# Two of the eight adaLN blocks of the second norm formed as rows on TensorE, the other VectorE blocks spread over six jobs

## What was changed

Blocks 6 and 7 of the eight are loaded into two buffers of their own (`ada_w3`), ahead of the output projection, and are formed as rows on TensorE behind job 4: `cond`, spread to 32 columns, is the stationary operand, and the eight blocks of 128 inputs go round four column groups of 32. ScalarE copies the bank of both blocks to SBUF, and behind job 6 TensorE turns the rows into columns of `pb` (`mix_columns`). Blocks 2 to 5 stay with VectorE, ahead of the evictions of jobs 0, 2, 3 and 5 instead of 0 to 3, so four of the jobs 0 to 5 have one where six had. Their partition sums move with them.

```diff
+MIX_ROWS = 2
+MIX_SUMS = ADA_MIX - MIX_ROWS
+MIX_AT = {0: 2, 2: 3, 3: 4, 5: 5}
...
+        ada_w3 = [at(f"ada_w3{i}", 121.25 + 8 * i, [P, KD, ADA]) for i in range(2)]
+        mix_pair = at("mix_pair", 52, [P, 2 * ADA])
...
+                if n == J_GLU + 4:
+                    sp_e.wait_ge(o_mm, 4)
+                    for i in range(MIX_ROWS):
+                        sp_e.dma_start(ada_w3[i][:, :, :], t["ada_w"][0, ADA0 + ADA_IN + MIX_SUMS + i]).then_inc(ada_in, 16)
-                if J_OUT + 4 <= n < J_OUT + KD:
+                if J_OUT + 4 <= n < J_OUT + MIX_SUMS:
                     mix_load(n - J_OUT)
...
+                    if first == J_OUT and j == 4:
+                        a.wait_ge(ada_row_mm, HALF0 + ADA_IN + 1)
+                        nc.scalar.activation(mix_pair[:, :], bank[1], ACT.Copy).then_inc(ada_row_ev, 1)
...
-                    if first == J_OUT and j < KD - 2:
-                        mix_step(2 + j)
+                    if first == J_OUT and j in MIX_AT:
+                        mix_step(MIX_AT[j])
...
+            def mix_rows():
+
+                pe.wait_ge(ada_in, 16 * (ADA_IN + MIX_ROWS))
+                for s in range(MIX_ROWS):
+                    for k in range(KD):
+                        rows = slice(32 * (k % 4), 32 * (k % 4) + 32)
+                        ins = mm(bank[1][rows, ADA * s:ADA * s + ADA], cond[:, k:k + 1].broadcast_to([P, 32]), ada_w3[s][:, k, :], start=(k < 4), stop=(k >= 4))
+                ins.then_inc(ada_row_mm, 1)
+
+            def mix_columns():
+
+                pe.wait_ge(ada_row_ev, HALF0 + ADA_IN + 1)
+                for s in range(MIX_ROWS):
+                    for b in range(ADA // P):
+                        c = ADA // P * (ADA0 + ADA_IN + MIX_SUMS + s) + b
+                        ins = mm(pb[:, c:c + 1], mix_pair[:, ADA * s + P * b:ADA * s + P * b + P], quarter[:, 0:1], start=True, stop=True)
+                ins.then_inc(ada_red, MIX_ROWS)
...
-                if 1 <= k < KD - 1:
-                    mix_sum(1 + k)
+                if k - 1 in MIX_AT:
+                    mix_sum(MIX_AT[k - 1])
+                if k == 4:
+                    mix_rows()
+                if k == 6:
+                    mix_columns()
```

## What the kernel has to compute

```python
cond = jax.nn.silu(c)
for layer in range(DEPTH):                                   # DEPTH = 2, D_MODEL = 1024
    mod = cond @ ada_w[layer] + ada_b[layer]                 # (1024) @ (1024, 6144)
    sh_m, sc_m, g_m, sh_f, sc_f, g_f = jnp.split(mod, 6, axis=-1)
    h = _modulate(_rms_norm(x, norm_mix_g[layer]), sh_m, sc_m)
    y = _mixer_ab(h, ...) if layer % 2 == 0 else _mixer_cd(h, ...)   # ends in a 1024x1024 projection
    x = x + g_m[:, None, :] * y
    h = _modulate(_rms_norm(x, norm_ffn_g[layer]), sh_f, sc_f)
    x = x + g_f[:, None, :] * _channel_mixer(h, ...)
```

## Where the time went without the edit

| what | value |
|---|---|
| time, median of 3 runs | 900.46 us (898.51 to 976.04) |
| profiled execution's own time | 897.16 us |
| its span, slowest core (core 0) | 895.4 us |
| spans of the eight cores | 888.4 to 895.4 us |
| PE busy | 853.3 us (95%) |
| DVE busy | 542.0 us (61%) |
| ACT busy | 322.1 us (36%) |
| chain that ended last: PE | 86% of the span |
| chain that ended last: DVE, DMA | 6%, 3% |

### One profiled run, no edit

One profiled execution on the slowest core, in us unless ns is written; L12 is line 12 of the kernel. 1 busy time (PEld: TensorE's weight loads), 2 busy tenths in 40 slices (PEclk: granted clock), 3 DMA queues, 4 the chain that ended last, 5 costly groups with the idle time before them and its releaser, 6 DMA issues.

```text
span 895.4 us, 17410 instructions; the slowest of 8 cores (888.4 to 895.4 us)
## 1 busy us (share of the span) xinstructions
PE 853.3 (95%) x7248; PEld 712.9 (80%) x7248; DVE 542.0 (61%) x1004; ACT 322.1 (36%) x540; POOL 197.2 (22%) x337
## 2 busy tenths in 40 slices
PE   4899999889999979999999999999999999989998
PEld 3677877556777867888888888888888899988998
DVE  1789758697166857877777747777763222344520
ACT  4366334477735226433341124444432211220000
POOL 4800078888400222111110001111111400000000
PEclk9799999999998998999999999999999999999999
DMA  9953322466324743555564544555543594989940
GB/s 284 321 142 100 113 86 68 130 151 156 118 79 137 242 145 131 188 211 212 212 238 170 226 164 142 188 188 188 206 140 115 194 285 144 328 268 318 325 152 21
DMA packets 44670, 161.76 MB, mean 181 GB/s; under 512 B 6160, under 2 KB 10672, under 8 KB 38192
## 3 DMA queue, kind: packets, MB, share of 16 engines
q1 hardware_dynamic: 44400, 160.05, 54.2%
q10 hardware_dynamic: 192, 0.61, 0.2%
HBM read 158.11 MB, written 0.43 MB: 177 GB/s over the span
## 4 chain that ended last, share of the span: by engine, by line
PE 86%; DVE 6%; DMA 3%; issue 3%; ACT 2%; SPq 0%; DVEq 0%; ACTq 0%
PE pj L1422 50%; PE pj L1409 8%; PE pa L1409 4%; PE pb L1409 4%; PE pj L1440 3%; PE pj L1731 2%; DMA ada_w<-in_ada_w 2%; PE pn L1645 2%; PE pj L1820 1%; PE pb L1447 1%; DVE w_lo L976 1%; DVE ada_acc L987 1%; DMA xT<-in_x 1%; PE pn L1592 1%; PE pj L1657 1%
## 5 line engine op out<-in xcount | busy, mean ns | idle before, releaser
L672 ACT ACTIVATE w_hi<-w_raw 128x1024 fp32r<-128x1024 f32 (+2 forms) x88 | 96.5, 1098 | 266.1 <-PE pj L1422 259.3
L1422 PE MATMUL pj<-h_hi,w_hi 128*128 128x512 f32 x448 | 177.6, 396 | 1.2 <-ACT gpad L913 1.2
L1422 PE MATMUL pj<-h_hi,w_lo 128*128 128x512 f32 x448 | 174.7, 390 | 0.0
L1422 PE MATMUL pj<-h_lo,w_hi 128*128 128x512 f32 x448 | 174.5, 389 | 0.0
L976 DVE TENSOR_TENSOR w_lo<-w_raw,w_hi 128x1024 fp32r<-128x1024 f32 (+2 forms) x88 | 112.8, 1283 | 87.3 <-ACT w_hi L672 87.0
L987 DVE SCALAR_TENSOR_TENSOR ada_acc<-ada_w,cond,ada_acc 128x256 f32<-128x256 f32 x216 | 111.2, 582 | 0.0
L1422 PEld LDWEIGHTS pj<-h_hi,w_hi 128*128 128x128 f32 x448 | 84.2, 188 | 22.3 <-issue 4.1
L1422 PEld LDWEIGHTS pj<-h_hi,w_lo 128*128 128x128 f32 x448 | 84.1, 188 | 18.3
L1422 PEld LDWEIGHTS pj<-h_lo,w_hi 128*128 128x128 f32 x448 | 84.2, 188 | 16.7
L646 POOL TENSOR_TENSOR hid_lo<-hidf,hid_hi 128x512 fp32r<-128x512 f32 x22 | 29.0, 1320 | 284.6 <-ACT hid_hi L918 284.6
L1422 PE MATMUL pj<-hid_hi,w_hi 128*128 128x512 f32 x176 | 70.2, 399 | 0.0
(11 more groups left out here) (328 smaller groups left out, 1481.1 us busy)
## 6 DMA issues: line engine op xcount, KB each, us to landing
ada_w<-in_ada_w SPq DMA_DIRECT2D x40, 1024.0 KB, 6.1
w_raw<-in_ffn_w_gate SPq DMA_DIRECT2D x24, 512.0 KB, 3.5
w_raw<-in_ffn_w_up SPq DMA_DIRECT2D x24, 512.0 KB, 3.9
w_raw<-in_ffn_w_down SPq DMA_DIRECT2D x16, 704.0 KB, 4.1
ring<-in_ffn_w_gate SPq DMA_DIRECT2D x17, 512.0 KB, 7.9
ring<-in_ffn_w_up SPq DMA_DIRECT2D x17, 512.0 KB, 8.5
ada<-in_ada_w SPq DMA_DIRECT2D x8, 1024.0 KB, 24.1
w_raw<-in_ab_w_in SPq DMA_DIRECT2D x16, 512.0 KB, 4.1
```

The source lines that it names most:

```text
L672: nc.scalar.activation(w_hi[u][:, 0:k, :], w_raw[u][:, 0:k, :], ACT.Copy).then_inc(w_hi_ready, 1)
L1422: ins = mm(acc[u], w[u][:, j, :], x(j), start=(i == 0 and p == 0), stop=(i == k - 1 and p == 2))
```

## Forecast, written ahead of the run

TensorE was taken to set the pace in the output projection: 3.0 us of added work less 2.3 us removed made 0.7 us more, counted as noise beside 900 us. The forecast was 900.5 us, range 896 to 904.5.

## On the chip

The edit cost 0.71% of the run time.

| what | before | after |
|---|---|---|
| time, median | 900.46 us | 907.47 us |
| ratio, 95% interval | 1 | 1.0071 (1.0051 to 1.0092) |
| profiled execution's own time | 897.16 us | 904.7 us |
| span of the slowest core | 895.4 us (core 0) | 902.9 us (core 4) |
| spans of the eight cores | 888.4 to 895.4 us | 889.7 to 902.9 us |

What follows compares the result with a forecast made beforehand.

Steps and rivals of the forecast that it cites:

- The step that failed: Output projection: the two early loads have some 30 us, so neither should be waited for; no time was added for them.
- The sum: TensorE's path in the output projection: 3.0 us coming on less 2.3 us leaving, or 0.7 us more.
- The rival: Output projection: w_lo wait not returned, job 1 delayed a microsecond or so by 2 MB; 903.5 us, no own chance given.
- rows and columns: TensorE, output projection: two blocks as rows add 2.0 us, the turn into columns about 1.0 us, together 3.0 us.
- two sums: TensorE, output projection: two partition sums of about 0.5 us each leave its path.
- the 1.28 us wait for w_lo: TensorE ahead of the output projection's last job: this wait goes, since VectorE has one block fewer in jobs 1 and 4.
- there was little to win: VectorE in the output projection: just about fast enough, so most of what the change takes from it was hidden already.

## Afterwards

### Why the prediction was wrong

The prediction was 900.5 us, 896 to 904.5, no change; measured were 907.47 us, slower by 0.71% (0.51 to 0.92).

**The main cause.** The change puts 2 MB of loads between the weights of output projection jobs 0 and 1, when 2 MB are on their way already. The weights of job 1 land late (10.0 us after their issue on core 0), ScalarE and VectorE wait for them ahead of the last step of the gating product, and so job 0, not job 1, stalls: TensorE waits 2.2 to 5.1 us on the eight cores for mixa_lo, the low part of the gated S5 output and an operand of job 0, where it had waited 0.35 us. With these two loads moved behind the weights of jobs 2 and 3, and all else of the change kept, the kernel took 901.44 us, ratio 1.0006 (0.9989 to 1.0024). With the early loads alone, added to the kernel before, the stretch from the S5 output to the channel mixer grew by 4.3 and 5.7 us in two measurements, of the change's 7.5.

**The step that failed.** The sum put the two early loads at nothing, since they "have some 30 us, so neither should be waited for". That is true of the loads themselves: TensorE never waited for the two blocks. But what counts is who queues behind them. From the first matmul of job 0 to the last eviction the median of the eight cores was 47.5 us before, 54.4 and 55.4 us in two measurements of the change, and 49.3 us with the two loads later. So the term put at nothing was 5.1 to 6.2 us. The trace of before held the numbers. On core 0, busy times by stretch (the last three columns are granted clock, DMA share and GB/s), then VectorE and ScalarE at the weights of the last gating block and of job 1:

```profile
263.00:266.00 3.00, 1.57 (x6) 0.65 (x4) 1.75 (x2) 1.18 (x2) 0.00 (x0) 1.00 0.88 259
266.00:270.00 4.00, 3.22 (x10) 2.75 (x11) 1.38 (x2) 1.59 (x2) 0.00 (x0) 0.61 1.03 303
270.00:274.00 4.00, 4.00 (x12) 3.09 (x11) 1.38 (x2) 1.64 (x3) 0.00 (x0) 0.54 0.81 259
```

```profile
274.81 0.69 DVE L976 TENSOR_TENSOR w_lo<-w_raw,w_hi 128x512 fp32r<-128x512 f32 x1 [1.68 <-ACT w_hi L672]
280.40 1.05 ACT L672 ACTIVATE w_hi<-w_raw 128x1024 fp32r<-128x1024 f32 x1
```

DMA moved 259 to 303 GB/s while the loads of blocks 2 and 3 were under way, so 2 MB more are about 7 to 8 us of it. The weights of job 1 could be issued only at 275.5, when VectorE was done with their buffer (274.81 and 0.69 us), and ScalarE took them at 280.40. Of these 5 us the load itself took 3.6, so little over 1 us was to spare. The Trainium skill, "DMA: Bandwidth & Descriptors", section "Queues, rings and completion order", says that each DMA engine takes the descriptors of a ring in order. The trace of core 0 after the change agrees: the small load was issued 4.4 us behind the first large one (274.36 less 269.96) and landed 10.0 us later, at 284.38, behind both (279.85 and 283.09).

**The rival was named, but with the wrong path and size.** The prediction gave job 1 a delay of "a microsecond or so" from the 2 MB ahead of its weights, for 903.5 us. It looked at job 1 alone. But the first to wait for these weights is ScalarE, ahead of a sigmoid that job 0 needs. With the split of these weights put behind the gating, and the loads left early, no wait of job 0 for mixa_lo was left on any core, and the stretch fell from 93.8 to 88.9 us. The Trainium skill, "PSUM — Partial Sum Buffer", section "Engine vs sequencer instructions", calls ScalarE's and VectorE's queues strict FIFO; the trace agrees: the sigmoid ran at 285.43, right behind the 4.66 us wait for a load that it has no use for.

**A second term was missing: the clock.** On seven of the eight cores the granted clock of TensorE falls to 0.50 at the stall, and the first matmuls behind it start 0.43 us apart instead of 0.23. From the first to the last of the projection's eight evictions it took 42.47 us with the change and 40.72 us with the loads later, as medians of eight cores: 1.75 us for the same work. The eighth core settles that this is the clock. It waited 3.12 us, its clock stayed at 1.00, and it took 40.72 us.

**The sums on TensorE's work were right.** Forecast were 3.0 us for rows and columns, less 1.0 for two sums. The rows took 1.86 us and the columns 0.90, a sum is worth 0.5, and first to last eviction took 1.8 us more with the loads later than before (40.72 against 38.94).

**What should come back came back in full on core 0 alone.** The prediction subtracted the 1.28 us wait for w_lo ahead of the last job. On core 0 the lateness there had cost 1.8 us in all (the last job started 7.74 us after the one before it, the four before it at 5.95 us), and it did come back: first to last eviction took 40.73 us before and 40.71 with the loads later. Two cores had lost 0.5 and 0.9 us to shorter waits (39.44 and 39.80 us before). The other five took 38.9 us before, so they pay the 1.8 us in full. With the loads later the median of the cores went from 894.0 to 896.4 us, while the slowest core, which sets the time, moved only from 900.56 to 901.44 us. That the forecast of no change would have held without the stall thus rests partly on which core was slowest.

**That there was little to win held.** VectorE's two blocks fewer gave at most those 1.8 us, on one core.

What stays open: the norm behind the output projection takes 6.16 us on some cores and 7.08 on others. The trace shows what the two are. On core 0 before the change the granted clock had fallen to 0.50 when TensorE's eight broadcast matmuls ran (332 to 334), and they took 2.08 us; on core 1 it was still 1.00 (329 to 330), and they took 1.16 us. The change has the longer form more often (median 7.08 against 6.29), but so has the kernel with the loads later on one of two chips, so it isn't shown to belong to the change. For the early loads alone and for the split behind the gating the time of the slowest core scattered too much to compare, so their cost is read from traces.

### What to carry to other kernels

A load moved earlier has two prices: whether it lands in time, and what queues behind it. Take its bytes over the DMA rate of that stretch, add what is on its way, and compare that with the slack of the very next loads. Then look who waits for those first: an in-order engine that prepares the next job ahead of finishing this one turns slack of the next job into a stall of this one.

### What the runs showed of the hardware

A stall can cost more than its length. After 5.1 us without work the granted clock of TensorE on core 0 was 0.50 from 288 to 292, and 0.89 in the next 4 us, in which it was busy throughout; over the jobs behind it this came to 1.75 us in the median. The length of the wait alone does not tell: a core that waited 2.17 us ran behind it at 0.50 (286 to 288) and lost 1.6 us, and one that waited 3.12 us stayed at 1.00 and lost nothing. With the early loads alone the same shows as 40.54 and 40.96 us from first to last eviction, against 38.94 before.

Products in column groups of 32 are cheap here: the sixteen products of the two blocks, 256 columns each in float32, show as 32 records and took 1.86 us from start to next matmul. That is 58 ns a record and 116 ns a product, where a matmul of 512 columns over the whole array in this kernel takes 227 ns.
